# Gate/up units of the feed-forwards: high and low products alternated on TensorE, with one wait ahead of both

## What was changed

`gate_up` had two loops over the 16 tiles of a unit: first all `by_high`, begun when the rounded unit was there (`w_high`), then all `by_low`, begun when the remainder was there (`w_split`). Now there is one loop, in which each tile's `by_high` is followed by its `by_low`, and only the wait for the remainder ahead of it. The remainder is made from the rounded unit, so that wait covers both. The same matmuls are made on the same operands. `gate_up_first` is not touched.

```diff
             def gate_up(b, n):
 
                 pe.wait_ge(*added.at(b - 1))
-                pe.wait_ge(*w_high.at(n + 3))
+                pe.wait_ge(*w_split.at(n + 1))
                 for a in range(2):
                     for k in range(KT):
                         by_high(b, n % parts, a, k)
-                pe.wait_ge(*w_split.at(n + 1))
-                for a in range(2):
-                    for k in range(KT):
                         mm = by_low(b, n % parts, a, k)
                 mm.then_inc(*unit_done.one())
```

## The program it belongs to

```python
D_MODEL, D_FF, SEQ = 1024, 2816, 256

def swiglu(x, w_gate, w_up, w_down):
    return (jax.nn.silu(x @ w_gate) * (x @ w_up)) @ w_down

def second_block(x, ...):
    for layer in range(2):
        hdn = swiglu(rmsnorm_2(x, ng[0]), ffn1_w_gate[layer], ffn1_w_up[layer], ffn1_w_down[layer])
        x = x + 0.5 * rmsnorm_2(hdn, ng[1])
        ...
        hdn = swiglu(rmsnorm_2(x, ng[4]), ffn2_w_gate[layer], ffn2_w_up[layer], ffn2_w_down[layer])
        x = x + 0.5 * rmsnorm_2(hdn, ng[5])
```

## The kernel as it stood

| what | value |
|---|---|
| median of 3 runs | 1948.52 us (1947.16 to 1951.32) |
| the profiled execution's own time | 1947.16 us |
| its span | 1945.3 us |
| mean granted TensorE clock, share of full speed | 0.924 |
| TensorE busy | 1748.8 us, 90% of the span |
| VectorE busy | 1106.0 us, 57% |
| ScalarE busy | 656.1 us, 34% |
| `by_high` (L2092), 1408 matmuls | 347.3 us busy |
| `by_low` (L2095), 1408 matmuls | 183.4 us busy |
| remainder (L2236), 132 operations | 301.5 us busy, 2286 ns each |
| 740 to 780 us, inside the first feed-forward | TensorE busy 40.00 of 40.00 us, clock 1.00; VectorE 31.07; ScalarE 18.61 |

### Profiler output for the unedited kernel

One profiled execution on the slowest core, in us unless ns is written; L12 is line 12 of the kernel. 1 busy time (PEld: TensorE's weight loads), 2 busy tenths in 40 slices (PEclk: granted clock), 3 DMA queues, 4 the chain that ended last, 5 costly groups with the idle time before them and its releaser, 6 DMA issues. The chain is left out here.

```text
span 1945.3 us, 30051 instructions
## 1 busy us (share of the span) xinstructions
PE 1748.8 (90%) x12670; PEld 1306.0 (67%) x12670; DVE 1106.0 (57%) x1993; ACT 656.1 (34%) x1037; POOL 10.5 (1%) x6
## 2 busy tenths in 40 slices
PE   6897889989988899999986999999998987769998
PEld 5342356763333588888875788878886876558887
DVE  4342254452322677773478677677777372658665
ACT  3111013331100554442244544464444312036443
POOL 0000000000000000000000000000000000200000
PEclk9898889988997999999978999999999988679999
DMA  9999972279999755424211455545542312045540
GB/s 366 415 420 421 421 297 81 93 290 419 420 420 421 319 195 190 166 104 186 101 52 48 162 183 192 187 160 195 187 159 95 119 38 89 4 151 182 189 170 23
DMA packets 58190, 405.27 MB, mean 208 GB/s; under 512 B 6416, under 2 KB 7824, under 8 KB 10432
## 3 DMA queue, kind: packets, MB, share of 16 engines
q1 hardware_dynamic: 58048, 403.25, 53.7%
HBM read 402.18 MB, written 1.05 MB: 207 GB/s over the span
## 5 line engine op out<-in xcount | busy, mean ns | idle before, releaser
L2092 PE MATMUL ps<-ffn_x,ffn_wh 128*128 128x512 f32 x1408 | 347.3, 399 | 7.6 <-DVE ffn_x L2229 6.8
L2092 PEld LDWEIGHTS ps<-ffn_x,ffn_wh 128*128 128x128 f32 x1408 | 266.1, 192 | 68.6 <-DVE ffn_x L2229 8.0
L2236 DVE TENSOR_TENSOR ffn_wl<-w,ffn_wh 128x2048 fp32r<-128x2048 f32 x132 | 301.5, 2286 | 1.6 <-ACT ffn_wh L2180 0.3
L2180 ACT CAST ffn_wh<-w 128x2048 fp32r<-128x2048 f32 (+1 forms) x140 | 252.9, 1807 | 4.5 <-PEq L715 3.5
L2095 PEld LDWEIGHTS ps<-ffn_x,ffn_wl 128*128 128x128 f32 x1408 | 180.5, 191 | 6.7
L2095 PE MATMUL ps<-ffn_x,ffn_wl 128*128 128x256 f32 x1408 | 183.4, 283 | 0.0
L2195 ACT COPY ffn_part_low<-ps 128x512 f32<-128x512 f32 x88 | 51.5, 585 | 327.6 <-PE ps L2095 326.7
L2240 DVE TENSOR_TENSOR ffn_z<-ps,ffn_part_low 128x512 f32<-128x512 f32 x88 | 60.8, 691 | 150.2 <-ACT ffn_part_low L2195 149.9
L2139 PE MATMUL ps<-ffn_wh,ffn_hidh 128*128 128x512 f32 x352 | 137.7, 391 | 0.6 <-issue 0.6
L2140 PE MATMUL ps<-ffn_wl,ffn_hidh 128*128 128x512 f32 x352 | 137.4, 390 | 0.0
L2141 PE MATMUL ps<-ffn_wh,ffn_hidl 128*128 128x512 f32 x352 | 137.0, 389 | 0.0
(11 more groups left out here) (588 smaller groups left out, 2721.1 us busy)
## 6 DMA issues: line engine op xcount, KB each, us to landing
w<-in_ffn_gu SPq DMA_DIRECT2D x88, 1024.0 KB, 4.8
w<-in_moe_gu SPq DMA_DIRECT2D x70, 1024.0 KB, 18.5
w_extra<-in_moe_gu SPq DMA_DIRECT2D x52, 1024.0 KB, 24.4
w<-in_ffn_dn SPq DMA_DIRECT2D x44, 1024.0 KB, 4.8
w_extra<-in_moe_dn SPq DMA_DIRECT2D x32, 1024.0 KB, 26.2
w<-in_moe_dn SPq DMA_DIRECT2D x26, 1024.0 KB, 26.1
sq<-in_moe_dn SPq DMA_DIRECT2D x6, 1024.0 KB, 27.9
sq<-in_moe_gu SPq DMA_DIRECT2D x6, 1024.0 KB, 25.0
```

The costliest lines, as they stand in the source:

```text
L2092: return nc.tensor.matmul(pair_of(b)[:, a], high[:, s, tile(a, k)], X[:, k], start=k == 0, stop=False)
L2180: nc.scalar.copy(high[:, n % parts, at], S.buf(units[n])[:, at]).then_inc(*w_high.one())
L2236: nc.vector.tensor_tensor(low[:, s], S.buf(units[n]), high[:, s], ALU.subtract).then_inc(*w_split.one())
```

## Expected

TensorE was taken to bound the kernel where the change acts; alternating adds nothing and late remainders 1.2 + 0.6 + 1.4 = 3.2 us, so 1948.5 + 3.2 is 1951.7, forecast as 1951.5 us. The range was 1945.0 to 1957.0 us.

## Measured

Run time went up by 0.62%.

| | before | after |
|---|---|---|
| median | 1947.23 us (6 runs, 1942.61 to 1951.32) | 1959.04 us (6 runs, 1955.12 to 1963.37) |
| ratio | | 1.0062, 95% interval 1.0047 to 1.0077 |
| span of the profiled execution | 1945.3 us | 1956.3 us |
| mean granted TensorE clock | 0.924 | 0.924 |
| TensorE busy | 1748.8 us | 1758.5 us |

The kernel became 0.62% slower, about 12 us. The two spans differ by 11.0 us, and 10.9 of them lie between the first and the last matmul of the four feed-forwards (753.99 and 764.86 us, worked out from the start times in the traces). Nothing moved outside them, and the clock is the same.

The account below looks back on a forecast made before the run.

Parts of the forecast that it names:

- the cost of alternating: Gate/up units: alternating wide and narrow products costs and gives nothing, 346 ns a pair within 2 ns, -2.6 to +2.6 us.
- The stalls: First unit behind each feed-forward's first down unit waits for its remainder: 1.2, 0.6 and twice 0.7 us, about 3.2 us.
- That nothing gives the time back: In the feed-forwards TensorE has no idle time and a full clock, so every gap is paid in full.
- The way to a gain: Gate/up units: weight loads hide better behind wide products, narrow ones fall from 119 to 113 ns, 7.7 us, so 1944.0 us.

## Looking back

### Why the prediction was wrong

**The main cause: alternating wide and narrow products makes each pair slower, 353 ns in place of 347.** In the steady part of the feed-forwards TensorE never rests, so this is paid in full: two units take 11.29 us in place of 11.11, and with the order alone changed, without any stall, the four feed-forwards took 7.9 us more (761.9 against 754.0 us). The prediction had put the cost of alternating at nothing, "346 ns a pair, as before, within 2 ns". That is the step that failed. It took the mean distance of the wide run (227 ns) and of the narrow run (119 ns) and took for granted that the means hold in any order.

What the traces show in its place (mean distances of starts between 700 and 820 us): in the old order 228 ns from a wide product to the next wide one and 119.5 from a narrow one to the next. Alternated, 236 ns from the wide product to the narrow one behind it and 117 from there to the next wide one. The wide product's slot grows by 8 to 9 ns and the narrow one's shrinks by 2 to 3. The old order shows the same thing once for each narrow run. These are the first products of a down unit behind one (timeline of the kernel before):

```profile
742.58 0.40 PE L2139 MATMUL ps<-ffn_wh,ffn_hidh 128*128 128x512 f32 x1
742.81 0.40 PE L2140 MATMUL ps<-ffn_wl,ffn_hidh 128*128 128x512 f32 x1
743.05 0.39 PE L2141 MATMUL ps<-ffn_wh,ffn_hidl 128*128 128x512 f32 x1
743.27 0.40 PE L2139 MATMUL ps<-ffn_wh,ffn_hidh 128*128 128x512 f32 x1
743.51 0.39 PE L2140 MATMUL ps<-ffn_wl,ffn_hidh 128*128 128x512 f32 x1
743.74 0.39 PE L2141 MATMUL ps<-ffn_wh,ffn_hidl 128*128 128x512 f32 x1
```

In the trace's nanoseconds the first five are spaced at 233, 236, 229, 232 and 231, and only then come steady 226 to 227. The estimate averaged over that. Behind alternated pairs nine of the first ten products of a down unit are slower (228 to 241 ns, one 224), and the unit takes 5.50 us in place of 5.47. With nothing but wide products around it, it took 5.44.

Rivals of this cause were tried and fell:
- It isn't the changed wait. With the old order and the new wait two units took 11.10 us in the steady state.
- It isn't the PSUM bank that a narrow product shares with the wide one ahead of it. With all neighbours of the alternated part in different banks a pair still took 353 ns.
- It isn't the change of weight buffer at each load, as far as wide products go. With all products 512 columns wide, alternated and grouped kernels both took 14.51 us for two units, with 226.7 ns for each product. And in the old order the 16 wide products of a gate/up unit behind a narrow run, whose weights all come from one buffer, start with the same slow slots (233, 236, 228, 233, 231 ns). Wide and narrow products alternated with all weights from one buffer were not tried.

So what costs is the neighbourhood of products of different width. How the engine comes by it isn't shown, and narrow products are not the only thing that brings it on: in the kernel with the old order and the new wait, the first wide products behind a stall, with 24 wide ones ahead of it, were 306, 235, 234, 235, 225, 230, 236, 229, 232 and 231 ns apart.

A reason that was considered, and is only argued, is the weight load. It starts as its predecessor's product starts (timeline of the kernel after):

```profile
740.45 0.40 PE L2092 MATMUL ps<-ffn_x,ffn_wh 128*128 128x512 f32 x1
740.45 0.19 PEld L2095 LDWEIGHTS ps<-ffn_x,ffn_wl 128*128 128x128 f32 x1
```

So a wide product's weights have only the narrow product's slot, half as long, to be loaded in. The Trainium skill, in "TensorE: Matmul & The Clock Gate", section "LDWEIGHTS (loading the stationary operand)", gives a load as its columns divided by 1.2, in ns. For 128 columns that is an estimate of 107 ns, about as long as 256 columns at 2.4 GHz: a narrow product would just cover a load, with nothing to spare, and a wide one twice. The records of this case give each load 187 to 192 ns, and yet the loads of a narrow run start 120 ns apart, so a record is longer than what a load holds up, and neither figure is confirmed as the load's share of a slot. A load of another length was not tried. Against this reason stands that the time is lost between a wide product and the narrow one behind it, whose load had a whole wide slot.

One further change of width in a unit (8 wide, 8 narrow, 8 wide, 8 narrow products) cost 20 ns, where the fifteen further ones of the alternated order cost 92 together. The start times account for the 20: the five slow slots behind a narrow run add some 28 ns, and the first narrow product behind a wide one takes 113 ns in place of 120. In the alternated order the next narrow product comes before those five slots are over; wide slots of 233, 241 and 236 ns then follow in turn, with narrow ones of 117, 120 and 113 behind them. Open stays why three of the four alternated groups of two units that began behind a stall ran at 349 ns a pair (11.18 us), the fourth at 356 (11.39 us).

**The stalls: right, and of the right size.** The prediction read that the remainder comes too late for the first unit behind the first down unit, by 1.2, 0.6 and twice about 0.7 us, 3.2 in all. In the changed kernel the four down units ahead lasted 1.31, 0.56, 0.55 and 0.78 us longer, 3.2 in all. That the sum fits so well is in part luck: each unit started 0.15 us behind the end of its remainder, which the prediction had left out, and TensorE came to three of the four points 0.16 to 0.20 us later than before, measured against the end of the remainder. With the wait alone it was 3.9 us. With the slow start of TensorE behind the stalls (0.5 us) and 0.4 us ahead of one of them, the feed-forwards were 4.8 us longer, and the kernel took 1954.3 us, 1.0027 (1.0014 to 1.0041) of the time before. In every other unit of the changed kernel, from a feed-forward's third on, the remainder ended at least 0.65 us ahead of the unit's first product, and no further stall arose.

**That nothing gives the time back: right.** TensorE was busy 40.00 of 40.00 us before and after, at a granted clock of 1.00, and the loss reached the end: 10.9 us in the feed-forwards, 11.0 in the span.

**The way to a gain: wrong in sign on the whole.** As the strongest way to the other side the prediction named that narrow products fall from 119 to 113 ns behind wide ones. They fell, to 117 in the mean and to 113 at every third pair, but the wide slots grew by more than that, 8 to 9 ns.

**The range** was 1945.0 to 1957.0 us around 1951.5. The measured 1959.04 lies above it by 2 us. The range had allowed 2 ns a pair either way; 1280 pairs at the measured 5.8 ns are 7.4 us.

### What to carry to other kernels

A matmul's spacing, read from a run of equal matmuls, holds for that run. Where products of different width are to be mixed on a TensorE that has no idle time, allow some ns for each pair (here 5.8), or look in the profile at the first few products behind a change of width: here the effect showed there beforehand, though its size when alternated had to be measured. A wait moved ahead cost only where the producer was late, and how late can be read from two rows, to some tenths of a us: the end of the producer and the start of the consumer, looked up at the start of a stage and not only in its steady state.

### What the runs showed of the hardware

- Products of 512 columns of fp32r follow each other at 226.7 ns at full clock (granted 1.00) where all products around them are as wide, in gate/up units with grouped and with alternated weights and in the down units between them. With products of 256 columns among them, wide slots grow: to 228 to 236 ns for three to five products behind a run of 8 or more narrow ones, and to 233 to 241 ns in steady alternation.
- Halving the columns doesn't halve the slot: 119.5 ns in place of 113. Only the first narrow product behind a wide run takes 113.
- Behind a stall TensorE needs 0.12 us more for the next two units than in the steady state (11.23 against 11.11 us in the old order), at a granted clock of 1.00: some 0.08 in the first slot (306 ns) and the rest in the nine behind it (225 to 236 ns), without any narrow product near.
